# The sample step of a hybrid recurrent trunk, rewritten with the states as moving side and the updates by row groups

## What was changed

The sample step gets generators of its own on every engine (`gdn_sample`, `gla_sample`, `ssd_sample`); the prompt chunks keep theirs. The reads of the states exchange the two sides: 4 or 8 columns of queries and keys of one sequence become the stationary side, 128 columns of the state the moving side, and the results of sequence b stand in the rows 32*(b%4) of a PSUM bank. They are copied to SBUF and transposed back. The updates are made one sequence at a time, with the 4 rows of a sequence, which lie at row group 32*(b%4), as contraction; the block-mask products on VectorE go, and keys, values and inputs are brought into these row groups by matmuls and transposes. The decay of the DeltaNet and GLA states moves from VectorE to ScalarE. Row broadcasts that took one matmul for each row become one product with ones. The order string runs the common stages alone first and ends with GLA's.

```diff
-SAMPLE_ORDER = "clclclglsgsglsglglglllllsllslslsgsgsgsggggggggg"
+SAMPLE_ORDER = "ccc" + "gsl" * 10 + "lglglgl"

+        def tokens(b):
+            return slice(DEC_SEQ * b, DEC_SEQ * (b + 1))
+        def group(b, rows=DEC_SEQ):
+            return slice(32 * (b % 4), 32 * (b % 4) + rows)

 # TensorE, gated DeltaNet
-                    for b in range(step.states):
-                        c = slice(h * n + b * DEC_SEQ, h * n + (b + 1) * DEC_SEQ)
-                        last = pe.matmul(ps[:, 3, 0:2 * HEADS * n].rearrange("p (e c) -> p e c", e=2)[:, :, c], s_of(h, b),
-                                         kqg[:, :, c], start=(h == 0 and b == 0), stop=False, skip_group_check=True)
...
-                        for b in range(2):
-                            last = pe.matmul(ps[:, b, :], kd[0:n, h * P:(h + 1) * P], uexp[0:n, b * 512:(b + 1) * 512],
-                                             start=True, stop=True)
...
+                pe.matmul(ps[:, 2, 0:2 * HEADS * n], ones, bx[:, 0:2 * HEADS * n], start=True, stop=True).then_inc(g_["bc"], 1)
...
+                for b in range(DEC_BATCH):
+                    i, r = b // 4, group(b)
+                    pe.matmul(ps[r, 1, i * 80:i * 80 + 72], cst[0:n, REV_S + DEC_SEQ * b:REV_S + DEC_SEQ * (b + 1)],
+                              tm[0:n, 0:72], start=True, stop=True)
+                    last = pe.matmul(ps[r, 1, i * 80 + 72:i * 80 + 80], ident[0:n, tokens(b)], tm[0:n, 96:104], start=True, stop=True)
...
+                for b in range(DEC_BATCH):
                     for h in range(HEADS):
+                        last = pe.matmul(ps[group(b, 8), 2 + b // 4, h * P:(h + 1) * P], kqs[:, h * 64 + b * 8:h * 64 + b * 8 + 8],
+                                         states[:, b, h * P:(h + 1) * P], start=True, stop=True)
...
+                        last = pe.transpose(ps[:, 2 + h // 2, c:c + P], g_skq[:, i * 512 + h * P:i * 512 + (h + 1) * P], ident)
...
+                for b in range(DEC_BATCH):
+                    for h in range(HEADS):
+                        last = pe.matmul(ps[group(b), b // 4 * 2, h * P:(h + 1) * P],
+                                         xt[0:n, h * n + DEC_SEQ * b:h * n + DEC_SEQ * (b + 1)],
+                                         rr[0:n, h * P:(h + 1) * P], start=True, stop=True)
...
+                    for h in range(HEADS):
+                        last = pe.matmul(ps[:, b % 4, h * P:(h + 1) * P], kd_b[group(b), b // 4, h * P:(h + 1) * P],
+                                         u_b[group(b), b // 4, h * P:(h + 1) * P], start=True, stop=True)
                     last.then_inc(g_["su"], 1)

 # TensorE, GLA: reads and updates
+                        last = pe.matmul(ps[group(b, 8), 5, c:c + P], L["qe"][:, g * 64 + b * 8:g * 64 + b * 8 + 8],
+                                         gla_states[:, b // 2, b % 2, g * P:(g + 1) * P], start=True, stop=True)
...
+                        last = pe.matmul(ps[r, 4 + b % 2, g * P:(g + 1) * P],
+                                         L["kb"][group(b), b // 4 * 256 + h * 64:b // 4 * 256 + (h + 1) * 64],
+                                         L["vb"][group(b), b // 4, h * P:(h + 1) * P], start=True, stop=True)

 # TensorE, SSD: reads and updates
+                    for t in range(4):
+                        last = pe.matmul(ps[group(b, 8), 6 + b // 4, t * P:(t + 1) * P], S["ce"][:, t * 64 + b * 8:t * 64 + b * 8 + 8],
+                                         ssd_states[:, b, t * P:(t + 1) * P], start=True, stop=True)
...
+                    for g in range(2):
+                        last = pe.matmul(ps[:, 6 + b % 2, g * 256:(g + 1) * 256],
+                                         S["bb"][group(b), b // 4 * 256 + g * P:b // 4 * 256 + (g + 1) * P],
+                                         S["xb"][group(b), b // 4, g * 256:(g + 1) * 256], start=True, stop=True)

 # ScalarE, DeltaNet (GLA alike, with 2 products for each sequence)
+                def decay(*of):
+                    for b in of:
+                        for h in range(HEADS):
+                            s, c = states[:, b, h * P:(h + 1) * P], h * n + DEC_SEQ * b + 3
+                            last = act.activation(s, s, ACT.Copy, scale=eg[:, c:c + 1])
+                        last.then_inc(g_["sm"], 1)

 # VectorE, DeltaNet (the other branches alike)
-                        dve.tensor_tensor(view(uexp[0:n, :], 8), over(uu[0:n, h * P:(h + 1) * P], 8),
-                                          each(cst[0:n, BMASK:BMASK + 8], P), MULT).then_inc(g_["ue"], 1)
-                        s = states[:, :, h * P:(h + 1) * P]
-                        dve.tensor_tensor(s, s, each(eg[:, h * n + 3:(h + 1) * n:4], P), MULT).then_inc(g_["sm"], 1)
...
+                for b in range(DEC_BATCH):
+                    dve.wait_ge(g_["su"], value(dve, step.update + b + 1))
+                    dve.wait_ge(g_["sm"], further(dve, step.layer * DEC_BATCH + b + 1))
+                    s = states[:, b, :]
+                    dve.tensor_tensor(s, s, ps[:, b % 4, :], ADD).then_inc(g_["s" if b == DEC_BATCH - 1 else "sa"], 1)
```

More of the change, by code:

```diff
@@ L568, in gdn @@
                 yield
-                def s_of(h, b):
-                    return gs[:, h * P:(h + 1) * P] if step.prompt else states[:, b, h * P:(h + 1) * P]
                 def through_state(bank, h, src):
                     c = slice(h * n, (h + 1) * n)
-                    return pe.matmul(ps[:, bank, c], s_of(h, 0), src[:, c], start=(h == 0), stop=(bank == 3),
+                    return pe.matmul(ps[:, bank, c], gs[:, h * P:(h + 1) * P], src[:, c], start=(h == 0), stop=(bank == 3),
                                      skip_group_check=True)
-                def through_states(h):
-                    for b in range(step.states):
-                        c = slice(h * n + b * DEC_SEQ, h * n + (b + 1) * DEC_SEQ)
-                        last = pe.matmul(ps[:, 3, 0:2 * HEADS * n].rearrange("p (e c) -> p e c", e=2)[:, :, c], s_of(h, b),
-                                         kqg[:, :, c], start=(h == 0 and b == 0), stop=False, skip_group_check=True)
[L586 to L607, removed]
                 pe.wait_ge(g_["x"], value(pe, step.level + 1))
@@ L614, in gdn @@
                 last.then_inc(g_["xtt"], 1)
-                if step.prompt:
-                    yield from value_of_keys()
+                pe.wait_ge(g_["s"], value(pe, o + 1))
+                pe.wait_ge(zeroed, further(pe, step.layer * 3 + 1))
+                pe.wait_ge(g_["kg"], further(pe, o + 1))
+                for h in range(HEADS):
+                    last = through_state(3, h, kg)
+                last.then_inc(g_["sk"], 1)
                 yield
@@ L629, in gdn @@
                     last.then_inc(g_["p"], 1)
-                    if l == 0 and step.prompt:
-                        turned()
+                    if l == 0:
+                        pe.wait_ge(g_["rt"], value(pe, o + 1))
+                        for h in range(HEADS):
+                            last = pe.transpose(ps[0:n, 3, h * P:(h + 1) * P], rt[:, h * n:(h + 1) * n], ident)
+                        last.then_inc(g_["rtt"], 1)
                     yield
@@ L655, in gdn @@
                 last.then_inc(g_["up"], 1)
[L656 to L662, removed]
+                for h in range(HEADS):
+                    through_state(2, h, qg)
                 pe.wait_ge(g_["u"], value(pe, o + 1))
                 for h in range(HEADS):
-                    last = pe.matmul(out[:, h * n:(h + 1) * n], uu[0:n, h * P:(h + 1) * P],
+                    last = pe.matmul(ps[:, 2, h * n:(h + 1) * n], uu[0:n, h * P:(h + 1) * P],
@@ L695, in gla @@
                 yield
[L696 to L706, removed]
+                gate_sums(step, L, tri, rev)
                 yield
@@ L720, in gla @@
                         pe.wait_ge(l_["kt"], further(pe, o + 1))
[L721 to L730, removed]
-                    yield
-                if step.prompt:
-                    pe.wait_ge(l_["s"], value(pe, o + 1))
-                    pe.wait_ge(zeroed, further(pe, step.layer * 3 + 2))
-                else:
-                    pe.wait_ge(st_in[1], further(pe, step.layer * 16 + 16))
+                    scores(step, L, l)
+                    yield
+                pe.wait_ge(l_["s"], value(pe, o + 1))
+                pe.wait_ge(zeroed, further(pe, step.layer * 3 + 2))
                 pe.wait_ge(l_["cp"], further(pe, step.score + step.levels + 1))
-                w_ = n // step.states
                 for h in range(HEADS):
@@ L742, in gla @@
                     g = h // 2
-                    for b in range(step.states):
-                        s_b = ls[r, g * P:(g + 1) * P] if step.prompt else gla_states[r, b // 2, b % 2, g * P:(g + 1) * P]
-                        pe.matmul(ps[:, 4 + h % 2, g * n + b * w_:g * n + (b + 1) * w_], s_b,
-                                  L["qe"][r, g * n + b * w_:g * n + (b + 1) * w_], start=(b == 0), stop=False,
```

(195 more changed lines are left out.)

768 lines of the change are left out of this document (543 added, 225 removed).

## The computation

```python
# gated DeltaNet, 4 heads, state S 128x128
u = sol[..., :GDN_DV] - jnp.einsum('bhik,bhkv->bhiv', sol[..., GDN_DV:], S)
o = (jnp.einsum('bhik,bhkv->bhiv', qc * jnp.exp(G)[..., None], S)
     + jnp.einsum('bhij,bhjv->bhiv', jnp.einsum('bhid,bhjd->bhij', qc, kc) * dec, u))
S = (jnp.exp(G_last)[..., None] * S
     + jnp.einsum('bhjk,bhjv->bhkv', kc * jnp.exp(G_last - G)[..., None], u))
# GLA, 4 heads, state 64x128
o = (jnp.einsum('bhik,bhkv->bhiv', qc * jnp.exp(Bc), S)
     + jnp.einsum('bhij,bhjv->bhiv', att, vc))
S = (jnp.exp(B_last[:, :, 0, :])[..., None] * S
     + jnp.einsum('bhjk,bhjv->bhkv', kc * jnp.exp(B_last - Bc), vc))
# SSD, 8 heads, state 64x128
y = (jnp.einsum('bhij,bhjp->bhip', att, xdt)
     + jnp.einsum('bhin,bhpn->bhip', cc * jnp.exp(A)[..., None], S))
S = (jnp.exp(A_last)[..., None] * S
     + jnp.einsum('bhjp,bhjn->bhpn', xdt * jnp.exp(A_last - A)[..., None], bc))
```

## Where the time went without the edit

| | us |
|---|---|
| median of 3 runs (lowest to highest) | 3773.92 (3773.37 to 3780.12) |
| profiled execution, its own time | 3774.59 |
| its span | 3772.8 |
| PE (TensorE matmul) busy in the span | 3421.3 (91%) |
| VectorE (DVE) busy | 1311.7 (35%) |
| ScalarE (ACT) busy | 745.6 (20%) |
| sample step of layer 0, from the first load of states to the last addition | 986.0 to 1125.2 |
| sample step of layer 1 | 2863.3 to about 3002.6 |

### Profiler output for the unedited kernel

One profiled execution on the slowest core, in us unless ns is written; L12 is line 12 of the kernel. 1 busy time (PEld: TensorE's weight loads), 2 busy tenths in 40 slices (PEclk: granted clock), 3 DMA queues, 4 the chain that ended last, 5 costly groups with the idle time before them and its releaser, 6 DMA issues. The chain is left out here.

```text
span 3772.8 us, 68663 instructions
## 1 busy us (share of the span) xinstructions
PE 3421.3 (91%) x25494; PEld 3237.4 (86%) x25494; DVE 1311.7 (35%) x1895; ACT 745.6 (20%) x1228; POOL 1554.7 (41%) x948
## 2 busy tenths in 40 slices
PE   8999899887877998999889998998778789989997
PEld 7999799766747998999889997997666479989997
DVE  2220275366444222221022202764564442132201
ACT  2110222223103112110021102322331021121100
POOL 4555466200004653555445554662000046535553
PEclk9999999999758999999999999999996589999999
DMA  3222122000102331222132222320001123312221
GB/s 120 89 87 84 57 89 89 26 0 0 63 25 99 89 92 58 86 88 85 51 96 87 88 83 62 89 85 19 0 0 63 59 73 89 93 57 89 89 83 65
DMA packets 77405, 258.84 MB, mean 69 GB/s; under 512 B 8272, under 2 KB 10064, under 8 KB 76496
## 3 DMA queue, kind: packets, MB, share of 16 engines
q1 hardware_dynamic: 76976, 256.43, 22.0%
q10 hardware_dynamic: 288, 0.49, 0.0%
HBM read 242.31 MB, written 14.58 MB: 68 GB/s over the span
## 5 line engine op out<-in xcount | busy, mean ns | idle before, releaser
L391 POOL TENSOR_SCALAR wh<-raw 128x1024 fp32r<-128x1024 f32 (+2 forms) x472 | 485.6, 1029 | 2116.7 <-PE ps L430 1199.5
L393 POOL TENSOR_TENSOR wl<-raw,wh 128x1024 fp32r<-128x1024 f32 (+2 forms) x472 | 1069.2, 2265 | 71.9 <-POOL wh L391 3.6
L426 PE MATMUL ps<-hh,wh 128*128 128x272 f32 x4896 | 1021.6, 290 | 56.3 <-DVE hl L1256 42.1
L430 PE MATMUL ps<-hh,wl 128*128 128x272 f32 x4896 | 1013.9, 289 | 0.0
L428 PE MATMUL ps<-hl,wh 128*128 128x272 f32 x4896 | 1012.8, 289 | 0.0
L426 PEld LDWEIGHTS ps<-hh,wh 128*128 128x128 f32 x4896 | 769.0, 190 | 66.6 <-issue 65.9
L428 PEld LDWEIGHTS ps<-hl,wh 128*128 128x128 f32 x4896 | 772.8, 190 | 0.0
L430 PEld LDWEIGHTS ps<-hh,wl 128*128 128x128 f32 x4896 | 769.8, 190 | 0.0
L1292 DVE TENSOR_TENSOR prod<-sil,ps 128x544 f32<-128x544 f32 x88 | 63.5, 721 | 696.8 <-PE ps L430 696.8
L426 PE MATMUL ps<-ah,wh 128*128 128x272 f32 x1408 | 295.3, 291 | 0.0
L430 PE MATMUL ps<-ah,wl 128*128 128x272 f32 x1408 | 289.5, 288 | 0.0
(11 more groups left out here) (303 smaller groups left out, 3731.2 us busy)
## 6 DMA issues: line engine op xcount, KB each, us to landing
raw<-in_up SPq DMA_DIRECT2D x176, 512.0 KB, 3.6
raw<-in_win SPq DMA_DIRECT2D x80, 512.0 KB, 3.6
raw<-in_merge SPq DMA_DIRECT2D x96, 384.0 KB, 3.1
raw<-in_down SPq DMA_DIRECT2D x64, 512.0 KB, 3.5
raw<-in_down SPq DMA_DIRECT2D x32, 384.0 KB, 3.1
raw<-in_wout SPq DMA_DIRECT2D x16, 512.0 KB, 3.6
states<-in_in_gdn SPq DMA_DIRECT2D x2, 2048.0 KB, 8.3
proj<-in_in_ssd SPq DMA_DIRECT2D x2, 2048.0 KB, 15.6
```

The source lines that it names most:

```text
L391: pool.tensor_scalar(hi, src, 1.0, 1.0, MULT, MULT).then_inc(hi_done, 1)
L393: pool.tensor_tensor(lo, src, hi.bitcast(F32), SUB).then_inc(lo_done, 1)
L426: pe.matmul(out, wh[:, j % SPLIT, k, :], mh_[:, c], start=a, stop=False)
L430: last = pe.matmul(out, wl[:, j % SPLIT, k, :], mh_[:, c], start=False, stop=b)
```

## Expected

PE was taken to set the pace of two unoverlapped 139 us sample steps; row-group overlap turns 98 us of products into about 49, each step into about 85, saving 108 us in all: 3666 us, range 3605 to 3730.

## On the chip

Change in run time: -2.6%.

The changed kernel took 3677.44 us (3677.06 to 3678.04) against 3775.35 us, the median of four runs of the kernel before: a ratio of 0.9739, 95% interval 0.9722 to 0.9756, 98 us less.

What follows compares the result with a forecast made beforehand.

Steps and rivals of the forecast that it cites:

- The reads and updates run side by side by row groups: Sample steps, TensorE: with four row groups at least twofold overlap at the low clock, 98 us become about 49.
- The price of the reads one by one, 0.47 us a product: Sample step: one fp32 product of 128 moving columns is two records, 0.47 us; reads and products of u 53 us.
- no gain without overlap: Sample step one after the other: 53 us reads and u, 45 updates, 9 transposes, 25 to 30 rest, about 135.
- VectorE no longer gates the updates: Sample step: VectorE's 56 us fall to some 35 and no longer gate the state updates.
- The step's length of 85 us: Each of two sample steps falls from 139 to about 85 us, saving 54 us a layer, 108 in all.
- the rival, extra hops between engines at a low clock: Sample step: groups fail to overlap, clock 0.5, some ten extra hops; about 150 us, 3796 in all; chance of slower 0.09.
- All they save comes off the end: Two sample steps, 139 us each, overlapped by nothing else: their whole saving, 108 us, shortens the kernel.
- The predicted total of 3666 us: Whole kernel: 3666 us after saving 108 us, range 3605 to 3730; chances 0.88 faster, 0.03 within 0.2%, 0.09 slower.

## Looking back

### Why the prediction was right on the whole, and where it was not

The main cause of the measured outcome is TensorE's own work in the two sample steps: each became 62.3 us shorter (139.2 to 76.8 us), of which 46 us are PE busy time and 16 us PE's idle time (25 to 9 us). The reads of the states, which now take the state as moving side, went from 43.4 to 11.4 us and the updates, now one sequence at a time without a spread operand, from 44.6 to 25.1 us in a step; about 5 us came from broadcasts made by one product with ones in place of one for each row (6.9 to 2.2 us), and some 16 us of products of u and of transposes, which the change adds, stand against it.

- **The reads and updates run side by side by row groups (blocks of 32 rows, one for each of four sequences): right, but the size was not.** With all reads written to one row group, and nothing else changed, they took 21.7 in place of 11.4 us, and the step grew by 8.1 us; with the updates taken from one group they took 36.1 in place of 25.1 us, and the step grew by 10.8 us. The overlap is thus 1.9-fold and 1.4-fold, where at least twofold had been forecast: this step was mis-sized, most for the updates. Together the groups are worth about 19 of the 62 us, if the two effects add. The Trainium skill says on the page "TensorEngine Tiling (Array Packing)", section Key Properties, that different tiles can load weights and multiply in parallel; the two runs agree.
- **The price of the reads one by one, 0.47 us a product, taken from a row at the low clock: too high, so "no gain without overlap" was wrong.** Without any overlap the 80 reads took 0.27 us each, and two thirds of the 32 us that the reads lost remain. At the low clock the price was nearly right: there the trace has 213 ns from one record of 128 columns to the next, 0.43 us a product. But the granted clock, 0.50 through the reads of the kernel before, was 0.84 and 1.00 in two of the three reads of that run, and at the high clock a record follows after 109 ns. All 160 records at 213 ns would take about 34 us; by this estimate, of the 21.7 us that are saved without the groups some 9 come from fewer records (256 to 160, 43.4 to 34 us) and some 12 from the clock (34 to 21.7 us). What raised the clock is not shown. Ahead of the rise PE had taken transposes and reads of 128 moving columns, and in the kernel before products of 4 or 8; but in the last 36.4 us of the changed step, with 128 or 256 moving columns in most products, it was busy 35.6 us and granted 0.51.
- **VectorE no longer gates the updates: true.** Its busy time fell from 55 to 35 us as forecast, and PE's idle time ahead of the updates from 15.4 us to nothing. With VectorE's products cut down in the kernel before and TensorE's products kept, the step was only 4.6 us shorter, and 10.8 us of these waits stayed, since VectorE's addition for one head still stood ahead of the next head's operand. That the end of this order gave back the rest is likely, but no run shows it alone.
- **The step's length of 85 us: near, 77 measured, in part because errors cancelled.** One after the other, the reads and the products of u had been put at 53 us and the updates at 45, halved by the overlap; measured were 18.2 and 25.1 us, together 43.3 against 49, the transposes 8.8 against 9, the rest about 25, forecast as 25 to 30. PE's idle time of 9 us shows that the rival, extra hops between engines at a low clock (150 us a step), did not come.
- **"All they save comes off the end": this step failed.** 124.7 us were saved in the steps and 97.0 in the span. The other 27.7 us were lost in stages that the change does not touch, nearly all because the table of constants had grown by 32 bytes and every buffer behind it had moved. With all buffers put back at their old addresses and the new sample step kept, the kernel took 3652.7 us, 25 us less than as changed, and each FFN the 411.4 us of before in place of 413.9. The predicted total of 3666 us lay 11 us from the measured 3677 because a step that was 8 us shorter than forecast, twice, stood against a loss that was not forecast at all: that the number came so near is luck, though the sign and the main mechanism are not.
- **The order of the stages, of which the prediction said nothing,** shows no part in the cause: with GLA's stages begun early again and ended before DeltaNet's, the time was 3678.2 us and the step 76.2 us. No other order was tried.

Left open: by what rule the addresses act. Moving the activation rows alone by another 32 bytes changed the FFNs (413.9 to 414.9 us each), so the address of these rows, which hold the moving operands of the weight products, has a part in it; whether the tables that moved with them have one was not tested. An odd or even multiple of 32 bytes is not the rule for the weight products.

### What to carry to other kernels

Where few rows meet many states, make the few rows the stationary side and let the state move, and give each sequence a row group of its own: products of different groups overlap. Look at how many products in a row share a group: the reads that came in runs of eight records (DeltaNet, SSD) gained 1.6- and 1.7-fold and those in runs of four (GLA) 3.2-fold, though no run changed the order alone. Test the rearrangement against the same products in one group, and look at the granted clock on both sides before a price is carried over. When a change enlarges a table in the middle of SBUF (the on-chip memory that holds the operands), compare the pace of the untouched stages before and after: here 32 bytes cost 25 us, a fifth of what the two steps had saved, and a tile at the end gave it back.

### What was not expected of the hardware

- The address of buffers changes the pace of back-to-back weight products: start to start 124.28 ns in the kernel before, 125.10 ns with the buffers behind the table 32 bytes on, 125.39 ns with the activation rows 64 bytes on, each the mean of the intervals under 160 ns in the first FFN, at the full clock; with the old addresses it was 124.27 ns.
- A PE that is busy 16.4 us of 17.0 with products of 4 moving columns kept a granted clock of 0.50, the lower level of 1.2 GHz; with 128 moving columns it was granted 1.00 over 4.1 us of SSD's reads in the changed kernel, after products and transposes of 128 columns had kept it busy. With 128 or 256 moving columns in most products it was busy 35.6 us of 36.4 in the last stretch of the same step and was granted 0.51.
- GLA's reads took 1.9 us with four row groups (granted clock 0.50) and 6.0 us with one (0.59), 3.2-fold; SSD's, granted 1.00 in both kernels, 4.2 and 7.1 us, 1.7-fold. With groups a record took about 0.06 us in both, but not for the same reason: by the start times in the trace, GLA's records begin four at a time every 213 ns or so, SSD's two at a time every 109 ns, and 213 and 109 ns are what a single record took at the two clocks with one group.
